# An mLSTM stage with key-query products made once per head, in another order of pairs

**Profiler page.** How to read it: one execution, slowest core, us unless ns; L and a number is a source line. 1 busy time by engine, 2 the same in 40 slices (tenths; PEclk the granted TensorE clock), 3 DMA queues, 4 the chain that set the end, 5 groups by cost and what they waited for, 6 DMA issues and landing times.

```text
span 1810.0 us, 31444 instructions
## 1 busy us (share of the span) xinstructions
PE 1657.3 (92%) x13046; PEld 998.2 (55%) x13046; DVE 784.5 (43%) x1580; ACT 361.7 (20%) x891; POOL 212.2 (12%) x225
## 2 busy tenths in 40 slices
PE   4999999899999999899999885999889997999984
PEld 1454475455444448654555444777578886555542
DVE  3069624366101112544235546592452114554555
ACT  1001025542000000312222112012631012111111
POOL 0300000000000000023333221000000000333321
PEclk8999999999999999999999997999999998999997
DMA  9722555630212323599569988432103465899994
GB/s 307 186 74 98 183 184 186 236 126 5 88 51 70 104 71 115 193 348 408 197 217 394 407 350 243 121 122 88 35 1 110 130 215 189 329 408 403 408 384 188
DMA packets 186815, 360.77 MB, mean 199 GB/s; under 512 B 22113, under 2 KB 106569, under 8 KB 186163
## 3 DMA queue, kind: packets, MB, share of 16 engines
q1 hardware_dynamic: 176800, 331.48, 51.3%
q0 software_dynamic: 8960, 22.87, 3.6%
q10 hardware_dynamic: 915, 4.42, 0.6%
HBM read 353.77 MB, written 10.35 MB: 201 GB/s over the span
## 4 chain that ended last, share of the span: by engine, by line
PE 66%; issue 13%; DVE 7%; POOL 5%; DMA 5%; ACT 3%; SPq 1%; DVEq 0%; POOLq 0%; ACTq 0%
PE psum L909 64%; DMA yab<-in_moe_w_gu 2%; POOL ys L859 2%; POOL qkT L842 2%; DMA uT<-in_moe_w_gu 1%; SPq L723 1%; PE psum L971 1%; DMA ring<-in_w_mod 1%; DVE hstat L1971 1%; DVE arena L2024 1%; PE psum L1346 0%; DVE ring L2255 0%; PE psum L1373 0%; ACT arena L1590 0%; POOL convT L818 0%
## 5 line engine op out<-in xcount | busy, mean ns | idle before, releaser
L909 PE MATMUL psum<-uT,ring 128*128 128x512 f32 (+1 forms) x1472 | 502.9, 502 | 0.0
L909 PEld LDWEIGHTS psum<-uT,ring 128*128 128x128 f32 x1472 | 279.9, 191 | 217.7 <-issue 200.8
L909 PE MATMUL psum<-ring,mo_tok 128*32 128x256 f32 x4992 | 310.5, 385 | 22.4 <-DVE ring L2255 20.7
L909 PEld LDWEIGHTS psum<-ring,mo_tok 128*32 128x32 f32 x4992 | 151.1, 110 | 138.6 <-DVE ring L2255 39.0
L909 PE MATMUL psum<-ring,v_tok 128*32 128x256 f32 x2496 | 152.3, 384 | 0.6 <-ACT v_tok L1698 0.4
L2255 DVE COPY ring<-yab 128x1024 f32<-128x1024 f32 x120 | 85.9, 752 | 123.7 <-PE psum L909 103.1
L1896 DVE SCALAR_TENSOR_TENSOR convT<-upad,cwT,convT 128x512 f32<-128x512 f32 (+1 forms) x240 | 132.4, 614 | 2.1
L2255 DVE COPY ring<-arena 128x1024 f32<-128x1024 f32 x120 | 81.0, 716 | 89.3 <-PE psum L909 66.0
L2089 DVE TENSOR_TENSOR arena<-psum,mqk 128x512 f32<-128x512 f32 (+1 forms) x16 | 8.9, 558 | 254.2 <-PE psum L909 254.2
L909 PE MATMUL psum<-ring,uT 128*128 128x256 f32 (+1 forms) x576 | 113.7, 357 | 0.0
L909 PEld LDWEIGHTS psum<-ring,v_tok 128*32 128x32 f32 x2496 | 75.8, 111 | 61.2 <-issue 16.0
(11 more groups left out here) (312 smaller groups left out, 1556.0 us busy)
## 6 DMA issues: line engine op xcount, KB each, us to landing
yab<-in_moe_w_gu SPq DMA_DIRECT2D x120, 512.0 KB
uT<-in_moe_w_gu SPq DMA_DIRECT2D x120, 512.0 KB
arena<-in_moe_w_dn SPq DMA_DIRECT2D x120, 512.0 KB
ring<-in_w_in SPq DMA_DIRECT2D x104, 512.0 KB, 4.7
ring<-in_w_mod SPq DMA_DIRECT2D x96, 512.0 KB, 6.1
ring<-in_w_out SPq DMA_DIRECT2D x16, 512.0 KB, 4.3
ring<-in_moe_w_gu SPq DMA_DIRECT2D x16, 512.0 KB, 8.2
ring<-in_w_a_out SPq DMA_DIRECT2D x8, 512.0 KB, 3.5
```

Source lines behind the costliest of these rows:

```text
L909: return nc.tensor.matmul(dst, lhsT, rhs, start=start, stop=stop)
```

**Starting point.**

- time, median of 3 runs: 1807.72 us (1807.6 to 1811.54)
- the profiled execution: 1811.84 us, span 1810.0 us, mean granted clock 0.969
- busy over the span: TensorE (PE): 1657.3 us (92%)
- VectorE (DVE): 784.5 us (43%)
- ScalarE (ACT): 361.7 us (20%)
- chain that ended last: PE 66%, issue 13%, DVE 7%, POOL 5%, DMA 5%, ACT 3%
- mLSTM units, layer 0: from the first bm at 364.0 us to the first branch gate at 426.8 us
- mLSTM units, layer 1: from 1315.4 us to 1355.5 us

**Task.**

```python
def mlstm_scan(q, k, v, ig, lf, state):
    ...
        b = jnp.cumsum(lfc, axis=1)
        log_d = b[:, :, None, :] - b[:, None, :, :] + igc[:, None, :, :]
        log_d = jnp.where(tril[None, :, :, None], log_d, -jnp.inf)
        inter = b + m[:, None, :]
        m_out = jnp.maximum(inter, log_d.max(axis=2))
        w_intra = jnp.exp(log_d - m_out[:, :, None, :])
        w_inter = jnp.exp(inter - m_out)
        qk = jnp.einsum("bjhd,bshd->bjsh", qc, kc) * w_intra
        num = jnp.einsum("bjsh,bshe->bjhe", qk, vc) + w_inter[..., None] * jnp.einsum("bjhd,bhde->bjhe", qc, C)
        den = qk.sum(axis=2) + w_inter * jnp.einsum("bjhd,bhd->bjh", qc, n)
        h = num / jnp.maximum(jnp.abs(den), jnp.exp(-m_out))[..., None]
    ...
def mlstm_bidir(q, k, v, gates, init_fwd, init_bwd):
    ...
    h_f, st_f = mlstm_scan(q, k, v, ig_f, lf_f, init_fwd)
    h_b, st_b = mlstm_scan(fl(q), fl(k), fl(v), fl(ig_b), fl(lf_b), init_bwd)
    return h_f + fl(h_b), st_f, st_b
```

**Change tried.** The key-query products ("kq") are made once per head, in PSUM banks 0 to 3, and stay there for both directions. Every bm uses bank 4, and the two halves of hv use banks 5 and 6. TensorE does hv of unit i-1 at step i, then bm of unit i+1, and at even steps the products of the next head. VectorE does `weights` of an odd unit ahead of `outputs` of the even one before it, and at even units the other way round. `triangles` is one operation for all blocks; the gate column goes into the exponential as its bias. The division of forward units is one operation for two tiles. The third transposition of modulation columns moves to the end of the units.

```diff
@@ -108,7 +108,7 @@
              + [("mo", h) for h in range(2)] + [("step", i) for i in (0, 1)] + [("step", i) for i in range(4, 17)]
              + [("unit", i) for i in range(5)])
 MOD_SPREAD = dict(zip(MOD_SPOTS, MOD_HALVES[1] + MOD_HALVES[2]))
-COLUMNS_STEP, COLUMNS_UNIT = 5, 6
+COLUMNS_STEP, COLUMNS_UNIT = 5, len(UNITS)
 
 
 def mod_at(layer, *spot):
@@ -183,6 +183,12 @@
         return 3
     if key == ("modt", 3):
         return 5
+    if key[0] == "kq":
+        return key[3]
+    if key[0] == "bm" or key == ("modt", 2):
+        return 4
+    if key[0] == "hv":
+        return 5 + key[3]
     if key[0] == "mo" and key[2] == 1:
         return 4 + key[3]
     return None
@@ -221,10 +227,11 @@
             order += [("modt", 1)] if l == 0 and i == COLUMNS_STEP else []
         order += [("cols", l)]
         n = len(UNITS)
-        for i in range(n + 2):
-            order += [("bm", l, i)] if i < n else []
-            order += [("hv", l, i - 2, t) for t in range(nt // 2)] if 0 <= i - 2 < n else []
-            order += [("st", l, i - 1, s) for s in range(TT)] if 0 <= i - 1 < n else []
+        for i in range(n + 1):
+            order += [("bm", l, 0)] if i == 0 else [("hv", l, i - 1, t) for t in range(nt // 2)]
+            order += [("bm", l, i + 1)] if 1 <= i < n - 1 else []
+            order += [("kq", l, i // 2, s) for s in range(TT)] if i % 2 == 0 and i < n else []
+            order += [("bm", l, 1)] if i == 0 else []
             order += [("modt", 2)] if l == 0 and i == COLUMNS_UNIT else []
         order += [("bga", l, 0), ("bgb", l, 0), ("bgc", l, 0)]
         order += [("yc", l, h) for h in range(NH)]
@@ -490,7 +497,7 @@
         gate_x, gate_l, gate_m, gate_em = sem("gate_negabs"), sem("gate_softplus"), sem("gate_m"), sem("gate_exp_m")
         rden_kept = sem("reciprocal_rows_kept")
         s_ready, p_exp, rden_ready = sem("scores_max_ready"), sem("probs_exp"), sem("reciprocals_ready")
-        tri_ready = sem("tri_ready")
+        tri_ready, forward_ready = sem("tri_ready"), sem("forward_weights_ready")
         hc_ready, hsq_ready, hvar, hstd, hn_ready = (sem("head_centered"), sem("head_squares"), sem("head_var"),
                                                      sem("head_std"), sem("head_normed"))
         merged_ready = sem("merged_ready")
@@ -1143,34 +1150,49 @@
                 for c in range(2):
                     for h in range(TT // 2):
                         wait_drained(pe, "mv", l, c, h)
-                for i in range(len(UNITS) + 2):
-                    if i < len(UNITS):
-                        h, d = UNITS[i]
-                        wait_bank(pe, "bm", l, i)
-                        done(mm(bank("bm", l, i)[:, 0:n],
-                                ident[0:64, 32 * d + h:32 * d + h + 1].broadcast_to([64, P]),
-                                negM_tok[:, 0:n]), "bm", l, i)
-                    if 0 <= i - 2 < len(UNITS):
-                        m = i - 2
-                        h, d = UNITS[m]
-
-                        wait_drained(pe, "st", l, m, TT - 1)
-                        for half in range(nt // 2):
-                            wait_bank(pe, "hv", l, m, half)
-                            for t in (2 * half, 2 * half + 1):
-                                tiles = scan_tiles(t, d)
-                                for s in tiles:
-                                    o = (t % 2) * (MH + 1)
-                                    last = mm(bank("hv", l, m, half)[:, o:o + MH + 1],
-                                              w_buf[:, 4 * (m % 2) + s, t * P:(t + 1) * P],
-                                              mv_tok[:, s, h, :], s == tiles[0], s == tiles[-1])
-                            done(last, "hv", l, m, half)
-                    if 0 <= i - 1 < len(UNITS):
-                        h, d = UNITS[i - 1]
-                        for s in range(TT):
-                            wait_bank(pe, "st", l, i - 1, s)
-                            done(mm(bank("st", l, i - 1, s)[:, 0:n], mqk[:, NH + h, s * P:(s + 1) * P],
-                                    mqk[:, h, 0:n]), "st", l, i - 1, s)
+                def maxima_rows(i):
+
+                    h, d = UNITS[i]
+                    wait_bank(pe, "bm", l, i)
+                    done(mm(bank("bm", l, i)[:, 0:n], ident[0:64, 32 * d + h:32 * d + h + 1].broadcast_to([64, P]),
+                            negM_tok[:, 0:n]), "bm", l, i)
+
+                def key_queries(h):
+
+                    for s in range(TT):
+                        wait_bank(pe, "kq", l, h, s)
+                        done(mm(bank("kq", l, h, s)[:, 0:n], mqk[:, NH + h, s * P:(s + 1) * P], mqk[:, h, 0:n]),
+                             "kq", l, h, s)
+
+                def weighted_values(i):
+
+                    h, d = UNITS[i]
+                    if d == 0:
+                        pe.wait_ge(forward_ready, NH * l + h + 1)
+                    else:
+                        wait_drained(pe, "kq", l, h, TT - 1)
+                    for half in range(nt // 2):
+                        wait_bank(pe, "hv", l, i, half)
+                        for t in (2 * half, 2 * half + 1):
+                            tiles = scan_tiles(t, d)
+                            for s in tiles:
+                                o = (t % 2) * (MH + 1)
+                                last = mm(bank("hv", l, i, half)[:, o:o + MH + 1],
+                                          w_buf[:, 4 * (i % 2) + s, t * P:(t + 1) * P],
+                                          mv_tok[:, s, h, :], s == tiles[0], s == tiles[-1])
+                        done(last, "hv", l, i, half)
+
+                for i in range(len(UNITS) + 1):
+                    if i == 0:
+                        maxima_rows(0)
+                    else:
+                        weighted_values(i - 1)
+                    if 1 <= i < len(UNITS) - 1:
+                        maxima_rows(i + 1)
+                    if i % 2 == 0 and i < len(UNITS):
+                        key_queries(i // 2)
+                    if i == 0:
+                        maxima_rows(1)
                     modulation(mod_at(l, "unit", i))
                     if l == 0 and i == COLUMNS_UNIT:
                         modulation_columns(2)
@@ -1633,7 +1655,8 @@
                         wait_ready(act, "hv", l, i - 2, nt // 2 - 1)
                     for s in range(TT):
                         if s < nt:
-                            last = f(w_buf[:, 4 * (i % 2) + s, s * P:(s + 1) * P], tri_buf[:, i % 2, s, :], ACT.Exp)
+                            last = f(w_buf[:, 4 * (i % 2) + s, s * P:(s + 1) * P], tri_buf[:, i % 2, s, :], ACT.Exp,
+                                     bias=gate_cols[:, s, r:r + 1])
                         for t0, t1 in scan_ranges(s, d, n):
                             last = f(w_buf[:, 4 * (i % 2) + s, t0:t1], bank("bm", l, i)[:, t0:t1], ACT.Exp,
                                      bias=gate_cols[:, s, r:r + 1])
@@ -2004,25 +2027,25 @@
 
                 def triangles(i):
                     h, d = UNITS[i]
-                    r = 32 * d + h
                     wait_ready(dve, "bm", l, i)
                     if i >= 2:
                         wait_drained(dve, "bm", l, i - 2)
-                    for s in range(nt):
-                        last = v.scalar_tensor_tensor(tri_buf[:, i % 2, s, :], bank("bm", l, i)[:, s * P:(s + 1) * P],
-                                                      gate_cols[:, s, r:r + 1], tri[:, d, :], ALU.add, ALU.add)
-                    last.then_inc(tri_ready, 1)
+                    v.tensor_tensor(tri_buf[:, i % 2, 0:nt, :], bank("bm", l, i)[:, 0:n].rearrange("p (s t) -> p s t", s=nt),
+                                    tri[:, d:d + 1, :].broadcast_to([P, nt, P]), ALU.add).then_inc(tri_ready, 1)
 
                 def weights(i):
                     h, d = UNITS[i]
                     wait_drained(dve, "bm", l, i)
                     for s in range(TT):
-                        wait_ready(dve, "st", l, i, s)
+                        wait_ready(dve, "kq", l, h, s)
                         own = [(s * P, (s + 1) * P)] if s < nt else []
                         for t0, t1 in joined(scan_ranges(s, d, n) + own):
                             w = w_buf[:, 4 * (i % 2) + s, t0:t1]
-                            last = v.tensor_tensor(w, bank("st", l, i, s)[:, t0:t1], w, ALU.mult)
-                        last.then_inc(drained_of("st", l, i, s), 1)
+                            last = v.tensor_tensor(w, bank("kq", l, h, s)[:, t0:t1], w, ALU.mult)
+                        if d:
+                            last.then_inc(drained_of("kq", l, h, s), 1)
+                    if d == 0:
+                        last.then_inc(forward_ready, 1)
 
                 def outputs(i):
                     h, d = UNITS[i]
@@ -2036,25 +2059,36 @@
                                                     ALU.mult, ALU.max))
```

(45 more changed lines are left out.)

**Forecast.** TensorE was taken to pace layer 0, its wait for VectorE's weights to matter in layer 1. Savings of 7 and 3.5 us gave 1807.7 - 7 - 3.5 = 1797 us, range 1791 to 1804.

**Outcome.** New time over old: 0.9964, so close to no change.

| | before | after |
|---|---|---|
| time, median of 12 runs each | 1810.91 us (1805.92 to 1814.03) | 1804.54 us (1800.72 to 1806.07) |
| ratio, 95% interval | | 0.9964 (0.9952 to 0.9977) |
| the profiled execution | 1811.84 us, span 1810.0 us | 1805.11 us, span 1803.3 us |
| layer 0, first bm to the transposes of yc | 83.4 us | 79.6 us |
| layer 1, the same | 51.0 us | 49.2 us |

The kernel is faster by 0.36%. A gain of about 0.6% was forecast (1797 from 1807.7 us). The last two rows are differences of starts in the timelines. In the profiled executions the two stretches together give 5.6 of the 6.7 us by which the spans differ. The code between them and behind them is unchanged and differs by 3 us in one direction and 2 us in the other.

What follows compares the result with a forecast made beforehand.

Steps and rivals of the forecast that it cites:

- key-query products made once per head: Layer 0, TensorE: products take 3.60 us of each unit, so making them once per head takes 14.4 us from TensorE.
- a pair of units takes 12.6 us: Layer 0: weights 2.1, outputs 2.1, triangles 0.7, exponentials 2.15, bm 1.0, products and weights behind them 4.5 us.
- 7 us less in all: Layer 0: the saving over four pairs, the last ones without modulation, with the modulation columns moved to the end.
- The step that failed in layer 0: Layer 0: pairs of about 12.6 us for 15.8 us before were to make it 7 us shorter.
- an unlikely case in which layer 1 loses 8 us: Both layers: new waits idle TensorE, its clock falls, layer 0 gains little, time 1814 us; chance of any slower ending 0.05.
- The step that failed in layer 1: Layer 1: weights of the odd unit overlap values of the even one, making the stage some 3.5 us shorter.
- The later pairs: Layer 1: a pair of units was to take about 8.1 us for 8.87, with exponentials and products in the chain.
- the 10.5 us of the sum: Both layers: 7 us from layer 0 and 3.5 us from layer 1, both expected to reach the end of the kernel.
- the products stand behind the bm that waits for ScalarE: Layer 0: next bm waits for the previous unit's exponentials, next head's products stand behind it, so not all 14.4 us returns.

**Why the prediction was right on where the gain comes from and too hopeful in its sum.**

- **Where the gain comes from.** It was forecast that key-query products made once per head free TensorE, which sets the pace in layer 0, and that with the new order a pair of units takes 12.6 us there for 15.8 us, 7 us less in all. In an execution in which the clock held, the products of one head followed those of the head before by 12.92 us, and layer 0 took 76.2 us for 83.4 us: 7.2 us less. The pair is 0.3 us longer than forecast largely because the exponentials of a unit took 2.5 us for 2.15: they now carry the gate column as a bias, which the forecast had left out. An exponential on the diagonal takes 392 ns with it and 300 ns without. In the Trainium skill, "ScalarE: Activation LUTs", section "What ACT_TABLE_LOAD costs", an operand that points to one value per partition adds about 93 ns to an activation; these runs agree, with 92 ns. That the total came out so close is in part luck. By the starts of the values, the first pair gave 0.3 us (15.50 for 15.83), the next two 1.9 and 1.7 us, and the way from the values of unit 6 to the branch gates 2.9 us (6.15 for 9.05).
- **The step that failed in layer 0.** The sum took every operation at full clock, and put the low clock into an unlikely case in which layer 1 loses 8 us. In the profiled execution of the changed kernel TensorE waited 1.75 and 1.26 us for ScalarE's exponentials in layer 0, the granted clock then fell to half, and the products behind each of these pauses took 5.40 us instead of 3.70. Twice 1.7 us are the 3.4 us by which this execution's layer 0, 79.6 us, is longer than in the other execution of the very same kernel. Of the 7 us forecast, 3.8 us were left.
- **The step that failed in layer 1.** It was forecast 3.5 us shorter; it was 1.8 us shorter (51.0 to 49.2) in both executions. The later pairs were forecast well (8.1 us, measured 8.23 for 8.87), but the sum gave this saving to all four pairs, and the first pair is longer than before: 10.84 us for 10.22, from the values of the first unit to those of the third. In it TensorE waits 1.63 us for VectorE's outputs, and the values behind that wait took 3.06 us instead of 1.83 at the low clock. The low clock is not what the forecast missed here, for the kernel before has it at the same place: products of 3.21 us for 1.89 behind a pause of 2.42 us, and a mean granted clock of 0.97 over the layer in both kernels. With spare products in nearly all of the layer's pauses the clock held in every unit, the first pair still took 9.57 us (spare products included), and the layer 47.9 us. How long the kernel before would take there with its clock held was not measured.
- **The measured outcome.** In the profiled execution the two stretches are 5.6 us shorter, for the 10.5 us of the sum; of what is missing, 3.2 us lie in layer 0 and 1.7 us in layer 1. The changed kernel, measured again, gave 0.9944 (0.9923 to 0.9966), about the 0.994 that was forecast, and its stretches were 9.0 us shorter. Over its 21 runs the time goes with the mean granted clock: the 13 runs below 0.9695 have a mean of 1804.6 us, the 5 above 0.9725 of 1796.9 us. For the kernel before, 33 runs beside the experiments give 1814.4 and 1807.8 us in the same two bands. Within a band the change is worth 10 to 11 us. This sorts runs by their clock and does not show that all of the difference in time is the clock's doing in these two stretches: behind layer 1, in code that the change leaves alone, the two profiled executions of the changed kernel differ by 2.9 us as well. The changed kernel's own pauses may be part of why its mean clock is the lower one (0.9696 for 0.9714).
- **The range** (1791 to 1804 us) missed the median by 0.5 us, and the median of the second set of runs, 1799.95 us, lies inside it. It also stood on three runs of the kernel before with a median of 1807.72 us; twelve gave 1810.91 us.
- **What it is not.** That the products stand behind the bm that waits for ScalarE costs nothing in layer 0: with the products moved ahead, a pair took 13.07 us, layer 1 became 7.1 us longer, and the kernel gave 0.9980 (0.9965 to 0.9996) of the time before. The gate column in the exponential gives nothing in layer 0: with it undone, the stretch took 76.1 us. And freeing TensorE did not pay by itself: the kernel before with the products of backward units cut to 32 columns gave 1.0006 (0.9990 to 1.0021). The reason is not that TensorE's work was hidden in layer 0. Where the clock held, a pair there took 12.98 us, for 14.82 before and 12.92 with the whole change; then pauses of 1.6 and 2.8 us and matmuls at half clock took the gain back. In layer 1, by contrast, a pair at full clock took 8.87 us with the products cut, just as before, so the 8.23 us of the change come from its other parts, most likely from the new order, in which values of one unit run beside VectorE's weights of the other. The new order was not run alone, and neither were the joined division and the later transposition of the modulation columns, so the shares in the whole stay open.

The main cause, then: the halved products and the new order shorten layer 0 by 7.2 us where the clock holds, and layer 1 by 1.8 us. Behind the pauses that the same order leaves on TensorE in layer 0 the clock fell in one of the two executions of the changed kernel, and that gave 3.4 us back. What decides in which executions it falls is open. In the Trainium skill, "TensorE: Matmul & The Clock Gate", section "Part 1: The HAM clock gate", how many matmuls run at the low clock at the start of a kernel differs between runs of the same kernel; the two executions here show the like in the middle of one, 5.40 and 3.70 us for the same products behind the same pause.

**What to carry to other kernels.**

Work taken off a busy TensorE is worth only what the next chain lets through, and once TensorE has pauses of one to three microseconds, as here, some of the freed time can come back as matmuls at half clock. In a forecast, put the low clock behind each new pause into the sum with a chance of its own, with what the matmuls behind the pause would cost at half clock. Count the first pair of a pipeline apart from the steady ones. Before a difference is put down to the clock, read the granted clock in windows of about 2 us, in the kernel before as well, which may already pay for it. An execution or two is not enough to tell whether a pause costs the clock, so profile the same kernel again.

**What the runs showed of the hardware.**

- The same instruction stream with the same pause of 1.75 us ahead of it ran its eight passes in 5.40 us in one execution and in 3.70 us in another. The granted clock of the stretch fell to 0.50 in the first and stayed at 1.00 in the second:

```profile
382.00:384.00 2.00, 1.35 (x3) 1.00 0.20 63
384.00:386.00 2.00, 2.00 (x6) 1.00 0.00 0
386.00:388.00 2.00, 2.00 (x12) 1.00 0.00 0
```

- One and the same execution shows it too. In layer 1 of the kernel with the products moved ahead of bm, values stood behind a pause of 1.76 us in three pairs in a row, and took 3.38, 1.83 and 2.58 us.
- With one pause of layer 1 filled by spare products, the clock still fell there (layer 1 took 51.9 us, for 49.2 us in the changed kernel; with triangles per block and nothing filled it took 51.4 us). With nearly all filled, it held (47.9 us). Each is one profiled execution.
- A bias column costs ScalarE 92 ns in an exponential of 128x128 (392 for 300 ns). On VectorE one operation over 512 columns with a broadcast mask took 0.69 us, four over 128 columns that add the gate column as well 1.13 us.
